# Reordering the scale sums and the softplus at the start of a decoder step on eight cores

**Profile.** One profiled execution on the slowest core, in us unless ns is written; L12 is line 12 of the kernel. 1 busy time (PEld: TensorE's weight loads), 2 busy tenths in 40 slices (PEclk: granted clock), 3 DMA queues, 4 the chain that ended last, 5 costly groups with the idle time before them and its releaser, 6 DMA issues.

```text
span 598.2 us, 10559 instructions; the slowest of 8 cores (584.1 to 598.2 us)
## 1 busy us (share of the span) xinstructions
PE 573.8 (96%) x4337; PEld 535.1 (89%) x4337; DVE 235.4 (39%) x533; ACT 213.9 (36%) x368; POOL 93.0 (16%) x163
## 2 busy tenths in 40 slices
PE   4999999998999968899999999999999999999998
PEld 3989999986776634699999999999999999999998
DVE  3983821949134325823333332002451333333000
ACT  5936239477745424424222221103414322222000
POOL 0042023231100470011111110000002111111000
PEclk9999999998999967999999999999999999999999
DMA  8923111162020477069888888887768899888860
GB/s 232 314 86 106 36 36 35 36 237 80 23 59 2 111 211 294 2 214 323 284 271 272 287 275 277 282 289 269 251 210 269 286 293 329 282 282 275 281 196 15
DMA packets 36592, 118.33 MB, mean 198 GB/s; under 512 B 4800, under 2 KB 8128, under 8 KB 36544
## 3 DMA queue, kind: packets, MB, share of 16 engines
q1 hardware_dynamic: 35264, 113.46, 57.9%
q0 software_dynamic: 1280, 4.20, 2.8%
HBM read 114.81 MB, written 2.83 MB: 197 GB/s over the span
## 4 chain that ended last, share of the span: by engine, by line
PE 79%; DVE 6%; ACT 5%; SPq 3%; another core or an unknown queue 2%; DMA 2%; issue 1%; POOL 0%; ACTq 0%; DVEq 0%
PE psum L696 56%; PE psum L565 8%; PE psum L540 8%; DMA slab_raw<-slabs 2%; PE psum L602 1%; DVE keep L1325 1%; PE psum L575 1%; PE psum L644 1%; PE psum L661 1%; DVE xc_then_h L1202 1%; SPq L440 1%; DVE k_columns L1234 1%; PE psum L632 1%; PE psum L673 1%
## 5 line engine op out<-in xcount | busy, mean ns | idle before, releaser
L696 PE MATMUL psum<-xn_a,slab_whole 128*128 128x138 f32 (+1 forms) x1536 | 181.8, 281 | 0.0
L696 PEld LDWEIGHTS psum<-xn_a,slab_whole 128*128 128x128 f32 x1536 | 181.4, 190 | 0.0
L696 PE MATMUL psum<-hidden,slab_whole 128*128 128x138 f32 x768 | 90.6, 281 | 0.0
L696 PEld LDWEIGHTS psum<-hidden,slab_whole 128*128 128x128 f32 x768 | 90.4, 190 | 0.0
L540 PE MATMUL psum<-xn_window_split,slab_hi 128*128 128x344 f32 (+1 forms) x288 | 69.0, 321 | 0.0
L1003 ACT ACTIVATE gate_conv<-gate_padded,params 128x142 f32<-128x142 f32 x48 | 24.2, 505 | 95.6 <-DVE gate_padded L1402 95.6
L1389 DVE TENSOR_TENSOR x_residual<-x_residual,psum 128x138 f32<-128x138 f32 (+1 forms) x32 | 9.6, 299 | 106.4 <-PE psum L696 106.4
L1399 DVE TENSOR_TENSOR gate_padded<-psum,rms_scale_own 128x132 f32<-128x132 f32 (+1 forms) x48 | 14.2, 295 | 92.4 <-PE psum L696 87.2
L540 PEld LDWEIGHTS psum<-xn_window_split,slab_hi 128*128 128x128 f32 x288 | 50.1, 188 | 0.3 <-issue 0.2
L565 PE MATMUL psum<-slab_hi,xn_window_split 128*128 128x512 f32 x144 | 47.9, 407 | 0.0
L540 PE MATMUL psum<-xn_window_split,slab_lo 128*128 128x344 f32 (+1 forms) x144 | 46.2, 321 | 0.0
(11 more groups left out here) (176 smaller groups left out, 717.8 us busy)
## 6 DMA issues: line engine op xcount, KB each, us to landing
slab_whole<-slabs SPq DMA_DIRECT2D x176, 512.0 KB, 4.8
slab_raw<-slabs SPq DMA_DIRECT2D x20, 512.0 KB, 4.6
x_window<-x SPq DMA_DIRECT2D x8, 517.0 KB, 12.3
out_cv<-v_tokens_odd SPq DMA_DIRECT2D x2, 512.0 KB
x_residual<-x SPq DMA_DIRECT2D x1, 560.0 KB, 5.0
out_y<-x_residual SPq DMA_DIRECT2D x8, 70.0 KB
mix_bias<-bs SPq DMA_DIRECT2D x1, 552.0 KB, 5.9
lru_gate_weights<-gate_w SPq DMA_DIRECT2D x1, 512.0 KB, 14.0
```

Source lines behind the costliest of these rows:

```text
L696: mm = pe.matmul(out[:, first:T], w.whole_block(n + r, k), src[:, r * KT + k, first:T], start=start and r == 0 and i == 0, stop=stop and last)
```

**Old kernel.**

| what | us |
|---|---|
| median of 3 runs | 621.61 (600.48 to 684.27) |
| the profiled execution, its own time | 600.0 |
| its span, slowest core (core 7) | 598.2 |
| spans of the eight cores | 584.1 to 598.2 |
| TensorE busy | 573.8 (96%) |
| VectorE busy | 235.4 (39%) |
| ScalarE busy | 213.9 (36%) |
| GpSimd busy | 93.0 (16%) |
| TensorE waits of core 7 up to 210 us: for the first slab / for ScalarE ahead of the third column sum / for GpSimd ahead of the key sums | 8.4 / 1.0 / 2.2 |
| granted TensorE clock, mean of the core | 0.983 |

**Reference program.**

```python
def rmsnorm(x, g):
    y = xf * lax.rsqrt(jnp.mean(xf * xf, axis=-1, keepdims=True) + EPS)
    return (y * g.astype(jnp.float32)).astype(x.dtype)

def rglru(xc, h0, w_r, b_r, w_i, b_i, lam):
    r = jax.nn.sigmoid(jnp.einsum('bthc,hcd->bthd', xf, w_r.astype(jnp.float32)) + b_r)
    i = jax.nn.sigmoid(jnp.einsum('bthc,hcd->bthd', xf, w_i.astype(jnp.float32)) + b_i)
    log_a = -C_LRU * r * jax.nn.softplus(-lam.astype(jnp.float32))
    a = jnp.exp(log_a).reshape(b, t, W_B)
    u = (jnp.sqrt(-jnp.expm1(2.0 * log_a)) * (i * xf)).reshape(b, t, W_B)
    _, h = lax.associative_scan(_lin_combine, (a, u), axis=1)

def even_mixer(xn, ...):
    proj = xn @ w_in
    q, k, v, xb, gb = jnp.split(proj, [...], axis=-1)
    ...
    xc, new_buf = causal_dwconv(xb, conv_buf, w_conv, b_conv)
    h, h_last = rglru(xc, h0, w_r, b_r, w_i, b_i, lam)
```

**Change tried.** The sums by token leave the block of sums ahead of the third x tile and become a job of their own behind it, with a bank from the ring; the ring begins one bank later. The first two column sums go ahead of the last matmuls of the second tile, the third behind them. ScalarE no longer waits for VectorE's first softplus step ahead of the column sums: the softplus exponential stands behind the logarithm of the token sums. VectorE's softplus stands behind its first convolution. Two slab splits of ScalarE (4 and 5) stand ahead of the token sums. What waited for the old token sums (ScalarE's k_squares_hi, GpSimd's copy of by_head) waits for the new job.

```diff
-FIRST_JOBS = [("x", 2), ("r", 0), ("i", 0), ("x", 3), ("k", 0), ("k", 1), ("r", 1), ("i", 1), ("ks", 0), ("k", 2),
+FIRST_JOBS = [("x", 2), ("tokens", 0), ("r", 0), ("i", 0), ("x", 3), ("k", 0), ("k", 1), ("r", 1), ("i", 1), ("ks", 0), ("k", 2),
...
-    for c, b in enumerate((6, 7, 6, 7)):
+    for c, b in enumerate((6, 7, 6)):
         banks.give(("sum", c), b)
-    ring = 6
+    ring = 7
...
                         if j and k == KT - 1:
-                            window_sums()
+                            window_sums((0, 1))
...
-
-            def window_sums():
+                window_sums((2,))
+
+            def window_sums(cuts):
                 pe.wait_ge(const_in, 16 * 4)
                 pe.wait_ge(sq_added, KT - 1)
-                for c, (a, b) in enumerate(CUT):
+                for c in cuts:
+                    a, b = CUT[c]
                     banks.wait_free(pe, ("sum", c))
                     banks.fill(pe.matmul(banks.out(("sum", c))[:, 0:b - a], ones[:, :], sums[:, a:b], start=True,
                                          stop=True), ("sum", c))
-                banks.wait_free(pe, ("sum", 3))
+
+            def token_sums():
+                banks.wait_free(pe, ("tokens", 0, 0))
                 for t in range(TOK):
                     a = t * P if t < KT else TAIL
-                    mm = pe.matmul(banks.out(("sum", 3))[:, t:t + 1], sums[:, a:a + P], ones[:, 0:1], start=True,
+                    mm = pe.matmul(banks.out(("tokens", 0, 0))[:, t:t + 1], sums[:, a:a + P], ones[:, 0:1], start=True,
                                    stop=True, skip_group_check=True)
-                banks.fill(mm, ("sum", 3))
+                banks.fill(mm, ("tokens", 0, 0))
...
@@ ScalarE, k_squares_hi(0)
-                    banks.wait_filled(act, ("sum", 3))
+                    banks.wait_filled(act, ("tokens", 0, 0))
...
@@ ScalarE, main program
             w.split_hi(act, 3)
-            act.wait_ge(minus_lam, 2)
-            act.activation(sp_steps[:, 2, :], sp_steps[:, 1, :], ACT.Exp, scale=-1.0).then_inc(exp_lam, 1)
             for c, (a, b) in enumerate(CUT):
                 banks.wait_filled(act, ("sum", c))
                 banks.take(act.activation(rb0[:, a:b], banks.out(("sum", c))[:, 0:b - a], ACT.Ln, scale=1.0 / D,
                                           bias=EPS), ("sum", c))
-            banks.wait_filled(act, ("sum", 3))
-            banks.take(act.activation(rcol[:, :], banks.out(("sum", 3))[:, 0:TOK], ACT.Ln, scale=1.0 / D, bias=EPS),
-                       ("sum", 3))
-            for c in range(4):
+            for c in range(3):
                 banks.wait_read(act, ("sum", c))
             act.activation(rb0[:, :], rb0[:, :], ACT.Exp, scale=-0.5).then_inc(rb0_ready, 1)
+            w.split_hi(act, 4)
+            w.split_hi(act, 5)
+            banks.wait_filled(act, ("tokens", 0, 0))
+            banks.take(act.activation(rcol[:, :], banks.out(("tokens", 0, 0))[:, 0:TOK], ACT.Ln, scale=1.0 / D,
+                                      bias=EPS), ("tokens", 0, 0))
+            act.wait_ge(minus_lam, 2)
+            act.activation(sp_steps[:, 2, :], sp_steps[:, 1, :], ACT.Exp, scale=-1.0).then_inc(exp_lam, 1)
+            banks.wait_read(act, ("tokens", 0, 0))
             act.activation(rcol[:, :], rcol[:, :], ACT.Exp, scale=-0.5).then_inc(rb0_ready, 1)
             w.split_hi(act, 6)
...
@@ GpSimd
-            banks.wait_filled(pool, ("sum", 3))
+            banks.wait_filled(pool, ("tokens", 0, 0))
...
@@ VectorE
             dve.tensor_copy(page_rows[:, :], page_f[:, :]).then_inc(rows_ready, 1)
-            softplus()
-
             dve.wait_ge(xw_lo, KT)
...
             evacuate("x", 0)
             evacuate("x", 1)
             conv(0)
+            softplus()
             w.split_lo_dve(dve, 5)
             evacuate("x", 2)
```

More of the change, by code:

```diff
@@ L731, in _ @@
                     value_block(j)
+                elif kind == "tokens":
+                    token_sums()
                 elif kind in "ri":
```

**Outcome.** The kernel now needs 1.2% more time.

The changed kernel took 608.27 us (median of 26 runs, 600.59 to 629.80), the kernel before 614.19 us (median of 26 runs, 593.92 to 684.27). The two medians don't compare: in many runs of either kernel the cores of one die or of both ran at a lower granted clock, so the ratio is taken from the undisturbed runs alone. It is 1.0116, with a 95% interval of 1.0074 to 1.0158: the change made the kernel slower by 1.2%, some 7 us. For single parts of the change I use the spans of cores 0 to 3 whose mean granted clock is at least 0.985. In the two profiles these four cores took 584.1, 585.6, 584.8 and 586.6 us before and 592.8, 593.0, 594.3 and 595.1 us after, 8.5 us more in the mean. Over all runs of the changed kernel their median is 593.9 us (112 spans).

The account below looks back on a forecast made before the run. TensorE was taken to bound the stretch. Removing 1.04 us and moving 1.90 us of token sums starts the tile earlier, but the bank wait of over 4 us ends the gates 3.3 us later: 603 us from 600.0, range 588 to 624.

Parts of the forecast that it names:

- The removed stall: TensorE ahead of the third x tile: the 1.04 us wait for ScalarE's column sums goes; tile starts near 36.2.
- The bank wait: Last two gate matmul groups of six: TensorE reaches them near 52, waits over 4 us for the third tile's banks.
- The rest of softplus, 4.5 us: VectorE's softplus behind ScalarE's exponential (near 50.0): takes 4.5 us as before, ending near 54.5.
- The clock: TensorE's granted clock around the bank wait: the prediction has no term for it.
- The loss stays to the end: After the gates: page gathers wait for the last value block, so the 3.3 us loss stays to the end.
- The forecast sum: End of the gates: near 57.3, where they ended at 54.02, so 3.3 us later.
- The rival: Behind the gates: VectorE and ScalarE slack returns the stall, 1.3 us gained, 598.7 us; no chance of its own.

**Why the prediction was right in direction and wrong in size.**

The forecast was 3 us more on 600 (0.5%); measured was 1.2%, some 7 us. The main cause of the 1.2% is a new wait of TensorE for PSUM banks, 6.8 us on all eight cores, in front of the second i-gate group of tile 0, together with the half clock that follows it. VectorE evacuates the third x tile, which frees those banks, only behind softplus. With VectorE evacuating the third x tile ahead of softplus, and everything else as in the change, that wait was 0 and the cores took 585.05 us, against 593.9 us with the change and 585.7 us without it. Neither half of the change costs this alone: the token sums moved alone gave 584.95 us (before 585.7 on that chip), softplus moved alone 586.8 us (before 587.1 on that chip).

- **The removed stall.** The prediction took 1.04 us out ahead of the third column sum. Right: that wait is gone, and the third x tile began at 37.57, which is 35.9 without the 1.7 us later start of that core; 36.2 was forecast. But the wait had stood on core 7 alone (0.2 us on core 6, none on the other six), so on the others there was no such gain.
- **The bank wait.** The prediction forecast that softplus, held behind the token sums, would keep VectorE from the third tile's banks, and that TensorE would reach them first. Right: the order of events is the one forecast, the exponential came at 49.3 (51.03 less 1.7) against "near 50.0".
- **The rest of softplus, 4.5 us.** Behind the exponential the prediction gave VectorE's softplus the 4.5 us that it took before. This is the step that failed: the term was mis-sized. It took 7.3 us (51.26 to 58.52), because GpSimd's three slab splits wait for the same token sums as ScalarE's exponential, start at the same time, and hold three of VectorE's steps for 0.92, 1.19 and 1.19 us in place of 0.16. This made the wait 6.8 us where "over 4 us" was forecast. With GpSimd's splits kept out of softplus and the rest of the order as in the change, the same steps took 0.16 to 0.17 us and the wait fell to 5.1 us; it would have fallen further, but one of the splits then fell on VectorE's slab remainders, which took 2.35 in place of 1.28 us. The Trainium skill, SBUF — State Buffer, "Who interferes with whom", has the rule: VectorE and GpSimd share one pair of ports, and a VectorE instruction with two SBUF inputs, or in one of the two-port modes, is blocked for the whole of a GpSimd instruction that reads SBUF and came first. By that rule, the trace agrees: the reciprocal, with one input, took 0.18 us in the middle of a split, and the two products behind it were each held until a split ended. The third held step has one SBUF input, and no trace shows whether it ran in a two-port mode. The profile of the kernel before had the same sign on core 7: a step of 128x9 elements (line 1264) took 1.25 us while GpSimd split slabs.

```profile
30.02 3.36 POOL L197 TENSOR_TENSOR slab_lo<-slab_raw,slab_hi 128x512 fp32r<-128x512 f32 x2 [29.58 <-DVE window_sums L1261]
32.16 1.25 DVE L1264 TENSOR_SCALAR minus_bias<-params 128x9 f32<-128x9 f32 x1
```

- **The clock.** The second step that failed: the prediction put the clock at nothing. On core 7 the granted clock stood at 0.50 until 66, 6 us after the wait, and the matmuls took 1.5 us more in the gates (2.67 for 1.16) and 1.6 us more behind them (35.76 for 34.14): 3.1 us, and from 1.7 us upwards on the others. About 0.3 us of it comes with any restart: with softplus' exponential ahead of the token sums, on a core whose clock stayed at 1.00, the same four gate matmuls took 1.43 us behind a wait of 3.5 us. The Trainium skill, TensorE: Matmul & The Clock Gate, "What's actually happening", says that an idle TensorE drops to half rate, 1.2 GHz, and regains 2.4 GHz under work; the rows agree. The price of a stall is the stall and the slow matmuls behind it.
- **The loss stays to the end.** Right on cores 0 to 3, where the spans grew by 8.5 us. On core 7 part came back: the 216 matmuls behind the gates ended 10.5 us later (98.63 against 88.16), the span 5.2 us. There the wait of 2.2 us for GpSimd ahead of the key sums was gone, and in the page-gather stretch of 210 to 250 us TensorE was busy for 34.6 in place of 31.0 us. That these gave the 5.3 us back is not shown; no run isolates them.

The forecast sum was 3.3 us. With 2.8 us for the held softplus steps and 3.1 us for the slow matmuls of core 7 it is 9.2 us; measured by the end of the 216 matmuls it is 10.5 - 1.7 = 8.8 us. The rival, that VectorE and ScalarE have slack enough and only the removed wait counts, fell: they do have slack, and with the late evacuation alone undone it shows (softplus ended just as late and the loss was gone), but TensorE waited for one item in VectorE's order and not for its total. The 1.3 us that this rival took off has no row behind it; the wait that was removed is 1.04 us.

**What to carry to other kernels.**

Before an off-path chain is put into a quiet place of an engine, look at what stands behind it there: if the next item frees a PSUM bank, put that item first, whatever the engine's busy share says. Moving one small job in a ring of banks changes which evacuation every later job waits for, so list the banks again. And when one event releases two engines at once, here ScalarE's exponential and GpSimd's splits, expect them to meet in what follows.

**What the hardware showed that I had not expected.**

VectorE steps of 128x4 elements, 0.16 us alone, took 0.92 to 1.20 us each while GpSimd ran 128x512 splits of 1.2 us; the two engines went turn by turn, one small step per split, in the changed kernel and again in two others. The evacuations from PSUM, with one input in SBUF, weren't slowed: on core 2 before, three of them took 1.34 us with a split at work beside them, and the three ahead of these, nearly all of them before the split began, took 1.36 us.

How often the half clock followed a wait ahead of the gates of tile 0 went by the wait's length, and not by that alone. Behind 6.8 and 5.1 us (the change, and the change with GpSimd's splits out of softplus) the granted clock fell to 0.50 on all eight cores, behind 3.5 us (the exponential ahead of the token sums) on six, behind 2.2 us (the exponential ahead and the splits away, together) on five, and behind 1.8 us (softplus moved alone, five cores) on none. The four gate matmuls behind the 2.2 us took from 1.43 to 2.66 us. After the 6.8 us the clock came back between 3 and 6 us after work had begun again.

The kernel before lost the clock too, and without a wait to blame: on cores 0 and 6 the granted clock fell to 0.50 within 1 us of the end of the 18 token-sum matmuls, while TensorE was busy, though it had stood still for at most 0.2 us ahead of them. The third x tile took 12.42 and 12.09 us there, and 11.38 us on the other six. With the token sums behind the tile it took 11.44 us on all eight.
